# Landing loads of the first expert weights in halves, each with its own semaphore, copied half by half

## The edit

The landing place gets a semaphore for each half of a pair (`w_landed`, now four) and a second set (`w_moved`, four) that counts the copies of each half. SyncE loads each landing pair in two loads of 1 MB, each with its own wait on `w_moved` of that half; each partition gets 8 KB from each load, of the 16 KB that lie together in memory. GpSimd waits for one half, copies it, and then for the other; the pair is given to TensorE when both are copied, by an increment of its own after a wait for its second copy.

```diff
-        w_landed = [sem(f"w_landed{i}") for i in range(LANDING // 2)]
+        w_landed = [sem(f"w_landed{i}") for i in range(LANDING)]
+        w_moved = [sem(f"w_moved{i}") for i in range(LANDING)]
...
+            def load_landing(e, c):
+
+                rows = w1[0, ds(e, 1), c // 2 * 2 * P:c // 2 * 2 * P + 2 * P, :].rearrange("a (p s) n -> p s (a n)", s=2)
+                at = 2048 * (c % 2)
+                sp.dma_start(landing[c // 2][:, at:at + 2048], rows[:, c % 2, :]).then_inc(w_landed[c], 16)
+
-            def load_first(e, passes, taken):
+            def load_first(e, passes, moved):
 
                 for c in range(0, KD, 2):
                     if c < LANDING:
-                        sp.wait_ge(w_ready[c // 2], taken)
-                        load_pair(e, c, landing[c // 2], w_landed[c // 2])
+                        for part in range(2):
+                            sp.wait_ge(w_moved[c + part], moved)
+                            load_landing(e, c + part)
...
                 if c == 4:
-                    load_pair(1, 0, landing[0], w_landed[0])
+                    for part in range(2):
+                        load_landing(1, part)
             sp.wait_ge(S["h2_ready"], 2 * TT)
-            load_pair(1, 2, landing[1], w_landed[1])
+            for part in range(2):
+                load_landing(1, 2 + part)
...
                     load_second(before, before_at)
-                    load_first(now, begun_at, before_at + 1)
+                    load_first(now, begun_at, before_at)
...
                 for n, src in enumerate((4 * fresh + 3, 2 * fresh + 4)):
-                    g.wait_ge(w_landed[n], loads)
                     g.wait_ge(w_used[n], i)
                     for part in range(2):
                         s = slice(2048 * part, 2048 * part + 2048)
-                        ins = g.tensor_copy(weights(2 * n, 2)[:, s], ring_pairs[:, ds(src, 1), s].rearrange("p a n -> p (a n)"))
-                    ins.then_inc(w_ready[n], 1)
+                        g.wait_ge(w_landed[2 * n + part], loads)
+                        g.tensor_copy(weights(2 * n, 2)[:, s], ring_pairs[:, ds(src, 1), s].rearrange("p a n -> p (a n)"))\
+                            .then_inc(w_moved[2 * n + part], 1)
+                    g.wait_ge(w_moved[2 * n + 1], i)
+                    g.sem_inc(w_ready[n], 1)
```

## The computation

```python
logits = hf @ w_router + b_router
top_val, top_idx = lax.top_k(logits, TOP_K)      # TOP_K = 4 of E = 32
...
def expert_block(args):
    xblk, e = args
    u = xblk @ w1[e] + b1[e]                     # w1[e]: 1024 x 2048
    return swiglu_clamped(u) @ w2[e] + b2[e]     # w2[e]: 1024 x 1024
```

## Where the time went without the edit

| | before |
|---|---|
| time, median of 3 | 1245.06 us |
| the profiled execution, its own time | 1244.4 us |
| its span | 1242.6 us |
| TensorE busy | 1174.2 us (94%) |
| GpSimd busy | 297.3 us (24%) |
| VectorE busy | 539.3 us (43%) |
| ScalarE busy | 168.5 us (14%) |
| DMA queue of the weights | 460.24 MB, 90.0% of 16 engines |
| idle time of TensorE before line 975 that a copy of line 2034 ended | 36.2 us |
| weight loads of 2 MB | 191, median 21.8 us from issue to landing |
| weight loads of 1 MB (the last pair, in halves) | 2, median 8.3 us |

### Its profile

How to read it: one execution, slowest core, us unless ns; L and a number is a source line. 1 busy time by engine, 2 the same in 40 slices (tenths; PEclk the granted TensorE clock), 3 DMA queues, 4 the chain that set the end, 5 groups by cost and what they waited for, 6 DMA issues and landing times.

```text
span 1242.6 us, 16928 instructions
## 1 busy us (share of the span) xinstructions
PE 1174.2 (94%) x6047; PEld 538.5 (43%) x6047; DVE 539.3 (43%) x923; ACT 168.5 (14%) x317; POOL 297.3 (24%) x164
## 2 busy tenths in 40 slices
PE   5999999999999999999999999998999999999996
PEld 1888888844333333333333333333333333333332
DVE  0574775345543342243542444433243434342244
ACT  1312521112100110010000111000000101000002
POOL 0001560001322222222331232222222422222220
PEclk9999999999999999999999999999999999999999
DMA  9944578879899999999898999999999899999995
GB/s 345 322 140 136 201 278 291 252 310 382 344 429 429 428 428 429 429 428 429 360 430 371 429 429 428 428 428 428 429 428 376 371 430 429 429 428 428 428 430 204
DMA packets 63979, 465.11 MB, mean 374 GB/s; under 512 B 7537, under 2 KB 32466, under 8 KB 36178
## 3 DMA queue, kind: packets, MB, share of 16 engines
q1 hardware_dynamic: 58736, 460.24, 90.0%
q10 hardware_dynamic: 5090, 4.26, 1.5%
q0 software_dynamic: 128, 0.26, 0.1%
HBM read 461.86 MB, written 1.05 MB: 373 GB/s over the span
## 4 chain that ended last, share of the span: by engine, by line
PE 55%; DMA 36%; POOL 4%; issue 1%; SPq 1%; ACT 1%; ACTq 1%; DVE 1%; POOLq 0%; DVEq 0%
DMA ring<-in_w 35%; PE bank L975 19%; PE bank L580 11%; PE bank L1072 9%; POOL ring L2034 4%; PE bank L936 3%; PE bank L855 2%; PE bank L1044 2%; PE bank L824 2%; PE bank L749 1%; PE bank L943 1%; DMA ring<-in_w_ada 1%; PE bank L602 1%; PE bank L664 1%; PE bank L600 1%
## 5 line engine op out<-in xcount | busy, mean ns | idle before, releaser
L975 PE MATMUL bank<-ring,gatesT 128*64 128x512 f32 x2176 | 486.9, 603 | 36.6 <-POOL ring L2034 36.2
L2034 POOL COPY ring<-ring 128x2048 f32 x132 | 251.1, 1931 | 764.8 <-DMA ring<-in_w 603.6
L975 PEld LDWEIGHTS bank<-ring,gatesT 128*64 128x64 f32 x2176 | 161.3, 138 | 354.6 <-issue 329.4
L1072 PE MATMUL bank<-ring,gatesT 128*64 128x512 f32 x1088 | 240.0, 592 | 2.0 <-POOLq L2020 1.1
L1612 DVE TENSOR_TENSOR ybT<-bank,modreg 128x512 f32<-128x512 f32 x68 | 43.8, 686 | 340.0 <-PE bank L975 340.0
L1072 PEld LDWEIGHTS bank<-ring,gatesT 128*64 128x64 f32 x1088 | 78.6, 137 | 157.2 <-issue 147.7
L580 PE MATMUL bank<-hT,ring 128*128 128x256 f32 x608 | 134.5, 380 | 0.0
L580 PEld LDWEIGHTS bank<-hT,ring 128*128 128x128 f32 x608 | 114.3, 190 | 16.5 <-issue 1.3
L1604 DVE TENSOR_TENSOR x_sb<-x_sb,bank 128x512 f32<-128x512 f32 x136 | 84.2, 681 | 40.0 <-PE bank L1044 39.8
L1629 DVE TENSOR_TENSOR gatesT<-bank,modreg 128x512 f32<-128x512 f32 x34 | 23.5, 692 | 154.2 <-PE bank L1072 154.2
L1944 ACT ACTIVATE gatesT<-bank 128x256 f32<-128x256 f32 x34 | 13.0, 383 | 531.2 <-PE bank L1057 528.4
(11 more groups left out here) (320 smaller groups left out, 734.2 us busy)
## 6 DMA issues: line engine op xcount, KB each, us to landing
ring<-in_w SPq DMA_DIRECT2D x191, 2048.0 KB, 21.8
ring<-in_w_ada SPq DMA_DIRECT2D x24, 1024.0 KB, 9.3
ring<-in_w_in SPq DMA_DIRECT2D x20, 1024.0 KB, 6.0
ring<-in_w_out SPq DMA_DIRECT2D x4, 1024.0 KB, 6.9
ring<-in_w_branch_gdn SPq DMA_DIRECT2D x4, 512.0 KB, 6.3
ring<-in_w_branch_lru SPq DMA_DIRECT2D x4, 512.0 KB, 7.3
ring<-in_w SPq DMA_DIRECT2D x2, 1024.0 KB, 8.3
ring<-modreg ACTq DMA_DIRECT2D x24, 64.0 KB, 3.1
```

What stands on the lines that cost most here:

```text
L975: mm = pe.matmul(bank[bU[half]][64 * group:64 * group + 64, :], hsel[:, k % 4, C64 * (k // 4):C64 * (k // 4) + C64], w[:, at:at + 512], st ...
L1072: mm = pe.matmul(bank[b][64 * group:64 * group + 64, :], actT[:, k % 4, 64 * (k // 4):64 * (k // 4) + 64], w[:, kk, 512 * group:512 * grou ...
L2034: ins = g.tensor_copy(weights(2 * n, 2)[:, s], ring_pairs[:, ds(src, 1), s].rearrange("p a n -> p (a n)"))
```

## A guess before measuring

The prediction took the DMA queue as the limit through most of the expert loop, with TensorE the limit only at second items. From 1245.06 us, 1.0 gained and 1.5 of cost gave 1245.6 us, range 1242.0 to 1249.5 us.

## Measured

New time over old: 1.0036, so close to no change.

The changed kernel took 1248.78 us (median of 6 runs, 1247.38 to 1249.84). The medians lie 4.2 us apart. The ratio, which is not exactly that of the medians, is 1.0036, with a 95% interval of 1.0024 to 1.0048: slower, clear of noise. One run of the halved loads alone (1528.91 us, at a granted clock of 0.75) was in a slow state and is left out of its median.

A forecast was written before the change was run, and what follows sets the result against it.

The forecast's parts named there:

- the slower case: Over the whole kernel: 0.1 to 0.2 us of extra queue time per expert, 1248 to 1250 us; slower by over 0.2%: chance 0.30.
- the sum itself: Whole kernel: 1245.06 us, less 1.0 us gained, plus 1.5 us of cost, gives 1245.6 us.
- The DMA queue is the limit: Most of the expert loop: 16 engines always busy at 428 GB/s, so a landing load issued 1.9 us earlier only waits longer.
- A gain of 0.5 us at each of the two second items: At experts with a second item: about 0.5 us left of 1.8 us, about twice, 1 us in all.
- pair 5's landing at 612.5 us: At a second item: four loads of 4.9 us follow pair 1, landed at 592.86 us; TensorE asks for pair 5 at 613.0 us.
- The relay on GpSimd: Between a pair's landing and TensorE: GpSimd's new wait takes about 0.1 us off the 1.85 us of one copy saved.
- 0.05 us per expert for two more loads and shorter packets: In about 30 experts: two more loads each, with packets half as long, cost 1.5 us in all.

## Review

### Why the prediction was right about the limit and wrong about the cost of the halves

The main cause of the outcome: cutting a landing pair of 2 MB into halves by columns makes every packet of its data 8 KB long and not 16 KB, and in the stretches where the DMA engines are busy all the time each further packet costs its engine about 9.4 ns. That is 0.15 us per expert (29.51 against 29.37 us, means of 24 and 22 turns). Over the kernel it is 7936 more packets on 16 engines, 496 each. Times 9.4 ns that would be an estimate of 4.7 us if the queue set the pace everywhere, and 3.6 us for the 24 full turns alone; 4.2 us were measured. With the landing pairs loaded whole but in packets of 8 KB, and the copies as before, the kernel took 1247.32 us against 1243.41 us for the kernel before beside it, 3.9 us of loss. With packets of 4 KB the loss was 11.2 us, and the cycle gives the same 9.4 ns for each further packet.

The time, 1248.78 us, lies in the stated range of 1242.0 to 1249.5 us, but 3.2 us above the forecast of 1245.6 us. The forecast put most weight on a time within 0.2% of the kernel before, and what came had a chance of 0.30. The range held it because it reached as far as the slower case; the sum itself had the outcome wrong: a small gain and a small cost that nearly cancel, where there was no gain and a cost three times as large.

Point by point:

- **The DMA queue is the limit, so an earlier landing load only waits longer: right.** The share of the 16 engines stayed at 1.01 from 440 to 558 us, and a load of 2 MB takes 25.6 us from issue to landing in the chain of waits after the change, against 25.3 us before. TensorE's waits moved as forecast, from the copied pairs 0 and 1 (36.2 us before, 23.5 us after) to pairs 2 to 5 (1.1 us before, 19.2 us after).
- **A gain of 0.5 us at each of the two second items (where an expert has over 64 tokens): wrong.** No gain was left there. The forecast set pair 5's landing at 612.5 us, and before the change it was indeed passed on at 612.4 us, against TensorE's need at 613.0 us. With 0.15 us more per expert since the queue filled, pair 5 came at 613.8 us, and TensorE waited 0.43 us for it. The forecast also left out that GpSimd passes pair 5 on before it turns to the copies of the second item. Before the change TensorE began the second item's first layer 0.15 us after the first pair was copied (615.69 + 3.73 = 619.42, TensorE at 619.57 us), so there was nothing to win by reaching pair 5 sooner. After it, the next first layer began 1.9 us later than before. GpSimd's copies for the second item, which start after the same run of register work behind pair 5 in both kernels, began 1.44 us later (617.13 against 615.69 us): that is pair 5's own delay, and the other 0.46 us come from the relay below. Whether copies half by half are worth anything elsewhere in the kernel stays open: beside a kernel before of 1243.41 us, the one with halved loads and whole-pair copies took 1247.10 us, the one with copies half by half and no relay 1246.19 us, and the intervals of the two ratios overlap (1.0022 to 1.0048 and 1.0016 to 1.0037).
- **The relay on GpSimd (its wait for its own second copy, and the separate increment that gives the pair on), taken at 0.1 us: mis-sized, small in effect.** It puts 0.35 us between the pairs. With whole loads it cost nothing measurable (ratio 1.0001, 0.9993 to 1.0010). Inside the change it is on the path at the second items: from the copies to the next first layer it takes 30.55 us with the relay and 30.09 us without it, at both. The change with the relay taken out was 0.26% slower than before (0.16 to 0.37), with it 0.36% (0.24 to 0.48); these intervals overlap, so the times alone don't prove the relay's share.
- **0.05 us per expert for two more loads and shorter packets, 1.5 us in all: this is the term that failed, too small by a factor of three.** It measured 0.15 us, all of it from the packets. It had been read from one pair of landings at the very end, two loads of 1 MB 2.44 us apart, "half of 4.9 us". The effect looked for is 0.07 us in 4.9 us, and 4 more packets per engine in 1 MB are worth 0.04 us; two starts of matmuls don't show that. At that place both loads had packets of 8 KB in either kernel, so nothing there compares the two lengths. The same pair of landings stands 2.43 us apart after the change. The forecast's own slower case, 0.1 to 0.2 us of queue time per expert and 1248 to 1250 us, was what happened.

Of the two things that the halves add, only one costs. Loads halved by columns and one load with the same packet length had the same cycle, 29.52 us in the mean of 22 turns, so a further load with its 16 small packets costs nothing that can be seen. The Trainium skill, page "DMA: Bandwidth & Descriptors", section "Anatomy of one DMA — SWDGE (gpsimd) path", states of DMAs issued from GpSimd that the write to the semaphore at the end is nearly free. The loads here are issued from SyncE, and their equal cycles agree with it. The same page, section "Why small descriptors are slow (HBM only)", states a fixed overhead of about 3 cycles for each packet inside the DMA engine, with a descriptor of 256 bytes as its example. The runs here show an overhead per packet too, of 9.4 ns, and at packets of 4 and 8 KB.

### What to carry to other kernels

Where the DMA engines are busy all the time, an earlier start of a load or of a copy buys nothing, and the form of the loads sets the pace: a further load by itself cost nothing that could be seen, and a shorter contiguous piece per partition cost about 9 ns per further packet and engine. A split that keeps the long pieces was not run; by these numbers it should be close to free. Read such a small cost from a cycle over many turns, not from one pair of events: even six turns left 0.01 us that looked like the price of a second load, and 22 turns showed none. And before a gain is counted in the stretch where the limit changes, look at the other engines' waits there: here DMA (pair 5, 0.6 us) and GpSimd (its copies, 0.15 us) both stood close ahead of TensorE.

### What the runs showed of the hardware that was not expected

- A packet costs its DMA engine 9.4 ns beside its bytes, when 16 KB are cut into 8 KB (29.52 against 29.37 us per 12 MB) and when they are cut into 4 KB (29.82 us): the rate falls from 428 to 426 and 422 GB/s at a share of 1.01 in all three.
- Two further loads per expert, with others standing behind them in the queue, cost no queue time that could be seen: 29.52 us per expert with them and without them, at the same packet length.
- A wait of GpSimd for its own instruction, followed by an increment, put 0.35 us between two copies.
- The granted clock of TensorE was 0.97 in the mean from 455 to 573 us before and 1.00 after. Windows before, and then after:

```profile
455.00:573.00 118.00, 108.44 (x490) 39.55 (x488) 40.66 (x72) 10.34 (x20) 29.84 (x16) 0.97 1.01 428
```

```profile
455.00:573.00 118.00, 107.14 (x492) 36.58 (x490) 43.59 (x72) 10.35 (x20) 30.11 (x16) 1.00 1.01 426
```

  Before, TensorE stood idle for up to 2.0 us at a time ahead of its first layer; after, for no more than 1.2 us, with its idle time (10.9 us in this window, 9.6 us before) spread over more waits. A mean of 0.97 is 2.4 GHz with short stretches at 1.2 GHz: before the change the granted clock was 0.50 from 564 to 566 us, behind an idle time of 1.95 us that had ended at 562.7 us. The change without the relay also has 1.00 in this window, and the four other kernels that copy whole pairs have 0.97 to 0.99. TensorE was not the limit there, so the fuller clock gained nothing.
